# Taking the products of constants out of TensorE's waits in a two-layer hybrid trunk

### What is the reference?

```python
for l in range(DEPTH):                      # 2 layers
    h = rms_norm(x, mix_norm[l])            # "h1"
    z = h @ w_in[l]
    u, q, k, v, g_ssm, g_attn = jnp.split(z, SPLITS, axis=-1)
    y_a = s5_branch(u, ...)                 # state-space branch, then GELU and GLU
    y_b = diff_attention(q, k, v, lam)      # with rotary, sub-norm
    m = sigmoid(g_ssm) * (y_a @ w_proj_ssm[l]) + sigmoid(g_attn) * (y_b @ w_proj_attn[l])
    x = x + m @ w_out[l]
    h = rms_norm(x, ffn_norm[l])            # "h2"
    if l % 2 == 0:
        x = x + swiglu(h, dense_w_gate, dense_w_up, dense_w_down)   # D_FF = 2816
    else:
        logits = h @ router_w               # top-2 of 8 experts, softmax of the two
        x = x + sum(gates[:, e:e+1] * swiglu(h, wg[e], wu[e], wd[e]) for e in range(8))
return rms_norm(x, final_norm)
```

### What was edited?

`idle_products` and its nine calls, 176 products in all, are taken out of TensorE's program. Nothing else is changed.

```diff
--- before.py
+++ after.py
@@ -1934,11 +1934,6 @@
                 for k, s in enumerate(srcs):
                     i = nc.tensor.transpose(dst[:, k * P:(k + 1) * P], s, ident[:, :])
                 i.then_inc(s_tr, 1)
-
-            def idle_products(n, b=7):
-
-                for _ in range(n):
-                    mm(bank(b)[:, 0:P], identb[:, :], maskb[:, :], start=True, stop=True)
 
             def to_T(l, name, n, groups=range(4)):
 
@@ -2071,9 +2066,7 @@
                 if l == 0:
                     to_T(l, "h1", 0, H1_ORDER)
                 else:
-                    idle_products(4)
                     to_T(l, "h1", 2, H1_ORDER[:1])
-                    idle_products(20)
                 for s in range(SEG - 2):
                     blk, h, nh = slot_block(s)
                     pair = PAIR_OF[blk]
@@ -2158,14 +2151,10 @@
                                     start=False, stop=(kk == 3))
                         i.then_inc(s_acc, 1)
                 if l == 0:
-                    idle_products(48, b=1)
                     to_T(l, "h2", 2 * l + 1, [2, 3])
-                    idle_products(16)
                 else:
                     to_T(l, "h2", 2 * l + 1, [0, 1])
-                    idle_products(36, b=1)
                     to_T(l, "h2", 2 * l + 1, [2, 3])
-                    idle_products(10, b=1)
                 if l == 0:
                     def gate_up2(j):
 
@@ -2243,7 +2231,6 @@
                     i = nc.tensor.transpose(bank(2 + g)[:, k * P:(k + 1) * P], hs_tok[:, (4 * g + k) * P:(4 * g + k + 1) * P], ident[:, :])
                 i.then_inc(s_hsw, 1)
 
-            idle_products(12)
             pe.wait_ge(s_S0, NT)
             for g in range(2):
                 for kk in range(4):
@@ -2265,7 +2252,6 @@
                     two = [(slice(q * P, (q + 1) * P), bank(b)) for q, c_, b in SCATTERS if c_ == c]
                     pe.wait_ge(s_ysh, last_round * 2 + (2 + c + 1))
                     if c:
-                        idle_products(10, b=2)
                         pe.wait_ge(s_ysl, 2)
                     for tk, b in two:
                         mm(b, ST[:, tk], ysh[:, cs], start=True, stop=False)
```

### What does the profiler show before the change?

How to read it: one execution, slowest core, us unless ns; L and a number is a source line. 1 busy time by engine, 2 the same in 40 slices (tenths; PEclk the granted TensorE clock), 3 DMA queues, 4 the chain that set the end, 5 groups by cost and what they waited for, 6 DMA issues and landing times.

```text
span 1450.5 us, 22263 instructions
## 1 busy us (share of the span) xinstructions
PE 1420.9 (98%) x8381; PEld 1200.3 (83%) x8381; DVE 1179.6 (81%) x1181; ACT 884.5 (61%) x879; POOL 143.2 (10%) x198
## 2 busy tenths in 40 slices
PE   7999999999999999999999999999999999999997
PEld 6878888999998888887888888888888888888885
DVE  7998786576467697876989888889898898888896
ACT  5334653443334345644767768777777777777774
POOL 2910100000000000101960000000000000000101
PEclk9999999999999999999999999999999999999999
DMA  7444445677454433454999999999999999999993
GB/s 285 136 151 149 157 154 194 231 260 242 155 190 196 177 131 125 151 189 161 366 408 401 400 360 398 387 363 411 354 395 392 359 401 372 381 391 364 403 392 145
DMA packets 94231, 408.87 MB, mean 282 GB/s; under 512 B 28753, under 2 KB 43217, under 8 KB 47698
## 3 DMA queue, kind: packets, MB, share of 16 engines
q1 hardware_dynamic: 75824, 391.28, 69.9%
q10 hardware_dynamic: 17186, 12.45, 2.6%
q0 software_dynamic: 1152, 4.19, 0.7%
HBM read 390.98 MB, written 14.16 MB: 279 GB/s over the span
## 4 chain that ended last, share of the span: by engine, by line
PE 84%; DVE 9%; ACT 2%; DMA 2%; issue 1%; POOL 0%; ACTq 0%; POOLq 0%; DVEq 0%; SPq 0%
PE psum L1919 26%; PE psum L1921 26%; PE psum L1920 26%; PE psum L1935 3%; DVE w_lo L603 3%; DMA w_raw<-in_stream 1%; ACT w_hi L597 1%; PE psum L1986 1%; PE psum L2031 0%; ACT prob L1116 0%; PE psum L2243 0%; ACT square_out L980 0%; DMA columns<-in_columns 0%; DVE zT_by_lag L1659 0%; PE psum L1961 0%
## 5 line engine op out<-in xcount | busy, mean ns | idle before, releaser
L603 DVE TENSOR_TENSOR w_lo<-w_raw,w_hi 128x2048 fp32r<-128x2048 f32 x267 | 608.1, 2293 | 128.5 <-ACT w_hi L597 127.1
L597 ACT ACTIVATE w_hi<-w_raw 128x2048 fp32r<-128x2048 f32 x267 | 509.6, 1915 | 257.6 <-PE psum L1921 196.9
L1919 PE MATMUL psum<-w_hi,hsT_hi 128*128 128x512 f32 x448 | 176.0, 393 | 0.8 <-DVE hsT_lo L1810 0.8
L1921 PE MATMUL psum<-w_lo,hsT_hi 128*128 128x512 f32 x448 | 174.5, 390 | 0.0
L1920 PE MATMUL psum<-w_hi,hsT_lo 128*128 128x512 f32 x448 | 174.3, 389 | 0.0
L1919 PE MATMUL psum<-w_hi,hT_hi 128*128 128x512 f32 x384 | 155.1, 404 | 4.1 <-DVE w_lo L603 2.8
L1921 PE MATMUL psum<-w_lo,hT_hi 128*128 128x512 f32 x384 | 150.7, 392 | 0.0
L1920 PE MATMUL psum<-w_hi,hT_lo 128*128 128x512 f32 x384 | 150.2, 391 | 0.0
L603 DVE TENSOR_TENSOR w_lo_more<-w_raw,w_hi_more 128x2048 fp32r<-128x2048 f32 x56 | 128.2, 2289 | 23.4 <-ACT w_hi_more L597 22.2
L597 ACT ACTIVATE w_hi_more<-w_raw 128x2048 fp32r<-128x2048 f32 x56 | 107.1, 1913 | 23.2 <-DMA w_raw<-in_stream 14.8
L1919 PE MATMUL psum<-hT_hi,w_hi 128*128 128x256 f32 x416 | 116.7, 281 | 1.0 <-DVE act_ff L1696 0.8
(11 more groups left out here) (420 smaller groups left out, 2652.0 us busy)
## 6 DMA issues: line engine op xcount, KB each, us to landing
w_raw<-in_stream SPq DMA_DIRECT2D x323, 1024.0 KB, 7.1
w_raw_more<-in_stream SPq DMA_DIRECT2D x40, 1024.0 KB, 7.9
h_rows<-one_row ACTq DMA_DIRECT2D x10, 512.0 KB, 6.5
round_rows<-h_rows SPq DMA_DIRECT2D x7, 512.0 KB, 6.7
y_rows<-y_slots ACTq DMA_DIRECT2D x7, 512.0 KB, 9.0
y_rows<-one_row ACTq DMA_DIRECT2D x4, 512.0 KB, 6.4
gain_row<-in_gain_rows SPq DMA_DIRECT2D x3, 512.0 KB
x_tok<-in_x SPq DMA_DIRECT2D x1, 1024.0 KB, 5.0
```

The source lines that it names most:

```text
L597: nc.scalar.activation(split_of(seg, i)[0], raw_of(seg, i), ACT.Copy).then_inc(s_hi, 1)
L603: nc.vector.tensor_tensor(l_, raw_of(seg, i), h.bitcast(F32), ALU.subtract).then_inc(s_lo, 1)
L1919: mm(out, lh, rh, start=start, stop=False)
L1921: return mm(out, lh, rl, start=False, stop=stop)
```

### What were the times without the change?

| | |
|---|---|
| three timed runs | 1455.04, 1456.17, 1456.54 us; median 1456.17 |
| profiled execution, its own time | 1453.48 us |
| its span, first to last instruction | 1450.5 us |
| mean granted TensorE clock | 0.997 |
| busy share of the span: TensorE | 98% (8381 products) |
| VectorE | 81% |
| ScalarE | 61% |
| GpSimd | 10% |
| bytes moved | 408.87 MB, 282 GB/s on the mean |

### Faster or slower?

New time over old: 1.0031, so close to no change.

| | before | after |
|---|---|---|
| median | 1455.58 us (18 runs) | 1459.70 us (18 runs) |
| lowest to highest | 1452.74 to 1458.95 | 1456.60 to 1463.59 |
| ratio, after to before | | 1.0031, 95% interval 1.0023 to 1.0039 |
| profiled execution, its span | 1450.5 us | 1456.0 us |
| mean granted clock, timed runs | 0.9958 (32 runs beside the first experiments) | 0.9908 (18 runs) |

The kernel is slower by 0.31%, 4.5 us by the ratio (3.3 to 5.7) and 4.1 by the medians. The clock says where to look: 0.0050 of 1457 us are 7.3 us of full clock that were not granted. The time lost is less, since part of the slow clock lies in waits and behind TensorE's last product. Two further runs of the kernel before, beside the last experiments, were in a slow state, with 2034 and 2035 us at a clock of 0.655; no ratio here counts them.

The account below looks back on a forecast made before the run. TensorE was taken to bound the kernel, the other engines waiting for it. A +1.2, B 0, C +2.9, router -0.1, D 0 sum to +4.0, 1457.5 against the profiled execution, 1460.2 us for timed runs; range 1456.8 to 1464.0.

Parts of the forecast that it names:

- The mechanism and the sum: Bare waits on TensorE make its clock fall to half on the work that follows; +4.0 us in all.
- Place A: Layer 0 to its FFN, 48 and 16 products out: one clock fall, +1.2 us, bounds 0 and 1.7.
- Place B: Layer 0 to layer 1, 4 and 20 products out: no fall expected, 0, bounds 0 and 1.6 us.
- Place C: Layer 1 to router and selection, 36, 10, 20 and 12 products out: falls cost +2.9 us, bounds 0 and 5.6.
- signs that I had named for being wrong: Clock stays at 1.00, first expert product moves under 2 us relative to 675.98, or expert rounds give time back.
- nothing covers it: Router and selection are a serial chain through VectorE, and the first expert product at 691.24 waits for its end.
- The gain at the router: The 10 products ahead of the router at 680.58 hold it up; without them -0.1 us, bound 0.53.
- Place D: The last scatter, 10 products out: only 0.6 us of wait opens; 0, bounds -0.1 and +0.5.
- The start as evidence on transposes: Dense products after the kernel's first transposes come each 0.23 us at once, so transposes count as work for the clock.
- The fall at 90: Layer 0's mixer, clock at 0.50 from 90.1 to 93.4 after a 2.8 us wait; its length there stays the old one.
- Nothing gives lost time back: From first layer to expert rounds TensorE waits little, so each microsecond it loses is one of the end.

Follow-up runs that it names:

- the run with transposes: Kernel before with each batch of n constant products replaced by n/2 fp32 transposes of the identity: 1455.14 us against 1454.49, ratio 1.0007.
- 86 us above: Kernel before plus 40 products of constants in TensorE's wait for `w_lo` at 86 us: 1453.34 us against 1455.57, ratio 0.9990.

### Why was the prediction right, point by point?

- *The mechanism and the sum.* Forecast +4.0 us and 1460.2; measured +4.5 by the ratio (+4.1 by the medians) and 1459.7. The changed part costs nothing in itself; the clock falls at A and twice at C. That the sum came within 0.5 us is partly luck: A was taken too low, one cover at C was missed, and the two errors have opposite signs.
- *Place A.* Taken at 1.2, bounds 0 and 1.7. In the profile +1.6, alone +2.2 (0.6 to 3.6). The fall came on the dense products, as at 90, and the transposes ran at the full clock there; I had weighted the case in which half of it falls into transposes and waits. In the kernel with A alone changed it began ahead of them but lasted twice as long. The upper bound was too low for that (2.0 us more from A to B in that profile): I had fixed one fall to 3.4 us after one example.
- *Place B.* Taken at 0: right, by a run of its own.
- *Place C.* Taken at 2.9; alone +2.9 (1.5 to 4.4), but 1.8 in the profile after, and less than 2 was one of the signs that I had named for being wrong. Router and selection lost about what was said (16 router products 1.1 us, 32 selection products 1.5). What I missed is a cover: before, the first expert product waited 0.77 us for `hsT_lo` behind the selection. In the profile after there is no wait at 695.14. The slower selection used it up: from its first product to the first expert product it is 5.12 us now and was 4.61, though its products take 1.5 us longer. So "nothing covers it" was the false step, worth 1.0 us of a slow selection. In the profile with C alone changed one stretch at half lasts 6.7 us and the place loses 2.5; that such longer stretches make up the rest on the mean is likely, but not shown.
- *The gain at the router.* Taken at -0.1. From the start of the transposes to the start of the router it is 1.40 us now and was 1.44. So 0.04, and it decides nothing.
- *Place D.* 0 taken, +0.1 in the profile.
- *The start as evidence on transposes.* The conclusion held, by the run with transposes, but the argument didn't: the changed kernel does the same transposes at its start, and its first dense products are slow (one each 0.43 us). Its timeline, beside the earlier trace rows:

```profile
11.34 4.05 PE L1935 MATMUL psum<-ident,x_normed 128*128 128x128 f32 x16 [5.26 <-DVE x_normed L1533]
16.12 0.77 PE L1919 MATMUL psum<-w_hi,hT_hi 128*128 128x512 f32 x1 [0.73 <-DVE hT_lo L1447]
16.68 0.63 PE L1920 MATMUL psum<-w_hi,hT_lo 128*128 128x512 f32 x1
```

- *The fall at 90* was named as something that would stay. It is absent from the profile after. There TensorE waits 1.6 us for `w_lo` where it waited 2.8, since its first dense products were slow and it came later. The rounds have 1.5 us more, as much as they differ between executions.
- *Nothing gives lost time back.* That didn't hold in layer 0's mixer either, where VectorE makes TensorE wait (last section).
- *One small sum.* A fall at A alone, with the gain of 0.1, adds up to 1457.3 and not 1457.5.

### What carries over to other kernels?

Where TensorE never waits long and the others wait for it, look at every stage border for waits with little work between them: products that nobody reads cost nothing there as long as real work still waits behind them, and they can save a whole stretch at half clock on what follows. They must carry work, and the wait must be there: where TensorE comes late, as at 86 us above, the batch stands in front of real work. Price such a fall by what TensorE does in it and subtract the wait that stands behind that work, since the lost time fills it first. A single profile shows one draw of falls, so their places and number have to be taken from several executions or from a version in which one place alone is changed.

### What did the runs show that I had not expected?

A fall doesn't need a wait. In the profiles of four of the kernels the clock falls at 388 to 390 us, where layer 0's FFN is interrupted by 128 products on 64 rows with 16 columns; in the others it doesn't, with the same instructions. TensorE isn't idle once in the 100 us before those falls. Such a stretch costs in full: A to B is 203.25 us in the kernel without C's products, where the fall lasts 6.8 us, and 199.85 in the kernel before. Its row, from the kernel without C's products:

```profile
387.90:394.50 6.60, 6.60 (x47) 5.04 (x46) 2.08 (x2) 0.38 (x1) 0.00 (x0) 0.50 0.07 9
```

The falls of one and the same program move. The first dense products ran at full distance from 15.3 us on in the kernel before, and at half clock until 20.8 in the changed one; at 90 us there was a fall in five profiles and none in the others. The five are those in which TensorE had just waited 2.82 us for `w_lo`; in the five others without a batch there it came later, after slow stretches at the start or near 57 us, waited 0.35 to 1.75 us, and kept the full clock. The kernel before gave timed runs with mean clocks from 0.993 to 0.997, and this goes with part of their spread of times: the 26 different runs at 0.997 have a mean of 1454.2 us, the 41 at 0.996 one of 1455.5. Nor does a fall always cost its half. In layer 0's mixer VectorE makes TensorE wait. The product at 88.81 and those after it lose 1.6 us by the fall at 90 (kernel before), against the same products of the kernel without C's, where the clock doesn't fall there. But the latter then waits 0.89 us for `w_lo` at 104.7, a wait that the kernel before no longer has, so 0.9 us come back and the fall costs 0.7. The kernel without C's had lost 1.6 us at its start, with the clock at half until 19.1, and got all of it back by shorter waits up to 89 us.
